# Routing from the unnormalised scaled residual during the output projection, and six expert buffers released early

## The edit

The logits and the transposes use `xs`, the new residual times its scale, before normalisation. A token's norm factor multiplies its logits, and later its gathered row (`hg_scaled`); the shift enters as a second product of the router's weights (`lgb`), as a per-feature bias where `xp` is written, and as a difference of the two shifts (`delta`) for the context tokens. `x1_sums` puts the logits and the transposes behind the chunks of the output projection on TensorE; GpSimd adds up seven of the eight squared tiles, and the sum over features is three narrow products. Two expert buffers are released after the second residual tile and four more after the fifth. The expert mask is ranked before the weights of the experts are known, and the weights are gathered after the packing. Packing uses three PSUM banks instead of two, and the products that put results back come in pairs. At the start, one slot of input-projection weights is loaded ahead of the last two modulation slots, and its two chunks are done between them.

```diff
-SLOTS = [("mod", j) for j in MOD_FIRST]
-SLOTS += [("uf", 0), ("uc", 0), ("mod", 8), ("uc", 1), ("mod", 9), ("mod", 10)]
+SLOTS = [("mod", j) for j in MOD_FIRST[:6]] + [("uf", 0)] + [("mod", j) for j in MOD_FIRST[6:]]
+SLOTS += [("uc", 0), ("mod", 8), ("uc", 1), ("mod", 9), ("mod", 10)]
...
-H2_BY_POOL = (1, 4, 6)
...
-                        sp.wait_ge(h2_turned, NT)
+                        sp.wait_ge(xs_turned, 2 * NT)
...
-            pool.memset(sel_eT[:].rearrange("p a n -> p (a n)").bitcast(F32), 0.0).then_inc(m_done, RING_M)
-            pool.memset(y_hi[:].bitcast(F32), 0.0)
-            pool.memset(y_lo[:].bitcast(F32), 0.0).then_inc(y_ready, 1)
-            for k in H2_BY_POOL:
-                pool.wait_ge(h2_scaled, k + 1)
-                for a, b, which in SEG:
-                    ins = pool.tensor_scalar(h2T[:, k, a:b], h2T[:, k, a:b], scale2[:, k, which:which + 1],
-                                             modT[:, 24 + k, which:which + 1], ALU.mult, ALU.add)
-                ins.then_inc(h2_ready_pool, 1)
...
+            for k in range(1, KT - 1):
+                pool.wait_ge(sq_ready, k + 1)
+                if k >= 2:
+                    pool.wait_ge(ssq_step, k - 1)
+                pool.tensor_tensor(sqsum[:], sq[:, 0, :] if k == 1 else sqsum[:], sq[:, k % 2, :], ALU.add).then_inc(ssq_step, 1)
+                if k in (1, 4):
+                    wait_lo(pool, last_chunk(WO0 - 1) if k == 1 else PRE_CH - 1)
+                    pool.memset(fin[:], 0.0).then_inc(m_done, 2 if k == 1 else 4)
+            pool.wait_ge(chunk_done, PRE_CH)
+            pool.memset(sel_eT[:].rearrange("p a n -> p (a n)").bitcast(F32), 0.0).then_inc(m_done, RING_M - 6)
...
-            act.wait_ge(ssq_step, KT)
-            act.activation(rstd[:], ps[:, 0, 0:N], ACT.Sqrt, bias=eps_t[:, 0:1], scale=1.0 / D).then_inc(std_ready, 1)
-
-            for k in range(KT):
-                if k in H2_BY_POOL:
-                    continue
-                act.wait_ge(h2_scaled, k + 1)
-                for a, b, which in SEG:
-                    ins = act.activation(h2T[:, k, a:b], h2T[:, k, a:b], ACT.Identity, scale=scale2[:, k, which:which + 1],
-                                         bias=modT[:, 24 + k, which:which + 1])
-                ins.then_inc(h2_ready, 1)
...
+            act.wait_ge(ssq_step, KT - 1)
+            act.activation(rt[:, 0, 40:43], ps[:, 3, S_COL:S_COL + 2 * NT:2], ACT.Sqrt, bias=eps_t[:, 0:1], scale=1.0 / D)\
+                .then_inc(std_ready, 1)
...
+            def seg_part():
+                act.activation(hg[:], delta[:], ACT.Copy, scale=cmb[:, C_SEG:C_SEG + 1]).then_inc(seg_shift, 1)
+
+            def cmb_copy(nx):
+                act.wait_ge(weighted, nx)
+                act.activation(cmb[:], ps[:, 7, 0:CX], ACT.Copy).then_inc(cmb_ready, 1)
+                act.wait_ge(cmb_ready, nx)
+                seg_part()
+
+            def hg_high(nx):
+                act.wait_ge(hg_full, nx + 1)
+                act.activation(hg_hi[:], hg[:], ACT.Copy).then_inc(hg_hi_ready, 1)
...
-            dve.wait_ge(x1_ready, KT)
+                dve.wait_ge(x1_ready, n + 1)
+                for a, b, which in SEG:
+                    ins = dve.tensor_scalar(xs[:, n, a:b], xT[:, n, a:b], scale2[:, n, which:which + 1], None, ALU.mult)
+                ins.then_inc(xs_ready, 1)
+                if n == 0:
+                    dve.tensor_tensor(dl[:], modT[:, 24:32, 0], modT[:, 24:32, 1], ALU.subtract)
+                    dve.tensor_scalar(rt[:, 0, 48:48 + EPG], iota_s[:, P - EPG:P], -1.0, float(P), ALU.mult, ALU.add)
+                if n == 5:
+                    for t in range(NT):
+                        ht_low(0, t)
+                if n == 6:
+                    dve.wait_ge(logits, 1)
+                    dve.tensor_copy(lg[:].rearrange("p t g -> p (t g)"), ps[:, 0, 0:108]).then_inc(lg_part, 1)
+            split_to(PRE_CH)
+            dve.wait_ge(logits, 2)
+            dve.wait_ge(gr_in, 64)
+            link(dve.tensor_tensor(lgb[:], ps[:, 2, 0:2 * (GROUPS + NE)].rearrange("p (a g) -> p a g", a=2),
+                                   b_gr[:].rearrange("p (a g) -> p a g", a=1).to_broadcast([P, 2, GROUPS + NE]), ALU.add))
+            dve.wait_ge(lg_part, 1)
+            dve.wait_ge(logits, 3)
+            link(dve.tensor_tensor(lg[:].rearrange("p t g -> p (t g)"), lg[:].rearrange("p t g -> p (t g)"), ps[:, 0, 108:216], ALU.add))
             dve.wait_ge(std_ready, 1)
-            link(dve.reciprocal(rstd[:], rstd[:]))
-            for k in range(KT):
-                dve.tensor_tensor(h2T[:, k, :], xT[:, k, :], rstd[:], ALU.mult).then_inc(h2_scaled, 1)
-            split_to(PRE_CH)
-
-            dve.wait_ge(logits_turned, 1)
-            dve.wait_ge(gr_in, 64)
+            link(dve.reciprocal(cx[:, :, C_R:C_R + 1], rt[:, 0, 40:43].rearrange("p (t a) -> p t a", a=1)))
             for t in range(NT):
-                ins = dve.tensor_tensor(lg[:, t, :], ps[:, 2, 36 * t:36 * t + 36], b_gr[:], ALU.add)
+                ins = dve.scalar_tensor_tensor(out=lg[:, t, :], in0=lg[:, t, :], scalar=cx[:, t, C_R:C_R + 1],
+                                               in1=lgb[:, min(t, 1), :], op0=ALU.mult, op1=ALU.add)
...
+            ht_low(1, 0)
             dve.wait_ge(ranks, 1)
-            link(dve.tensor_copy(rk[:], ps[:, 3, 0:12].rearrange("p (t g) -> p t g", t=NT)))
-            link(dve.tensor_copy(tot[:], ps[:, 3, 16:28].rearrange("p (t g) -> p t g", t=NT)))
-            for t in range(1, NT):
-                link(dve.tensor_tensor(rk[:, t, :], rk[:, t, :], tot[:, t - 1, :], ALU.add))
-                link(dve.tensor_tensor(tot[:, t, :], tot[:, t, :], tot[:, t - 1, :], ALU.add))
-            dve.wait_ge(consts_ready, 9)
-            link(dve.tensor_tensor(rk[:], rk[:], goff[:].rearrange("p (a g) -> p a g", a=1).to_broadcast([P, NT, GROUPS]),
-                                   ALU.add))
+            dve.wait_ge(consts_ready, 11)
+            link(dve.tensor_tensor(rk[:], ps[:, 2, 256:268].rearrange("p (t g) -> p t g", t=NT),
+                                   goff[:].rearrange("p (a g) -> p a g", a=1).to_broadcast([P, NT, GROUPS]), ALU.add))
...
+            def hg_scaled(nx, bank=6):
+                dve.wait_ge(gathered, nx + 1)
+                dve.wait_ge(seg_shift, nx + 1)
+                dve.scalar_tensor_tensor(out=hg[:], in0=ps[:, bank:bank + 2, :].rearrange("p a n -> p (a n)"),
+                                         scalar=cmb[:, C_R:C_R + 1], in1=hg[:], op0=ALU.mult, op1=ALU.add).then_inc(hg_full, 1)
+
+            def hg_low(nx):
                 dve.wait_ge(hg_hi_ready, nx + 1)
-                dve.tensor_tensor(hg_lo[:], ps[:, bank:bank + 2, :].rearrange("p a n -> p (a n)"), hg_hi[:].bitcast(F32),
-                                  ALU.subtract).then_inc(hg_ready, 1)
-
-            def mask_e(nx):
-                dve.wait_ge(cmb_ready, nx + 1)
-                dve.tensor_scalar(mask[:], cmb[:], 0.0, None, ALU.is_gt).then_inc(mask_ready, 1)
+                dve.tensor_tensor(hg_lo[:], hg[:], hg_hi[:].bitcast(F32), ALU.subtract).then_inc(hg_ready, 1)
...
+            dve.tensor_tensor(cx[:, :, C_MASK:C_R], o1[:], o2[:], ALU.add).then_inc(comb_ready, 1)
             dve.tensor_tensor(rt[:, :, 20:21], rt[:, :, 17:18], rt[:, :, 16:17], ALU.subtract).then_inc(exp_gap, 1)
-            link(dve.tensor_tensor(e_sel[:], o1[:], o2[:], ALU.add))
-            for t in range(NT):
-                ins = dve.tensor_tensor(m32[:, t, :, :], og[:, t, :].rearrange("p (g a) -> p g a", a=1).to_broadcast([P, GROUPS, EPG]),
-                                        e_sel[:, t:t + 1, :].to_broadcast([P, GROUPS, EPG]), ALU.mult)
-            link(ins)
...
+            dve.tensor_tensor(cx[:, :, 0:EPG], o1[:], o2[:], ALU.add).then_inc(comb_ready, 1)
+            dve.wait_ge(comb_ready, 1)
             link_item = link
             select_e(0, 3)
+            hg_scaled(0, 5)
+            hg_low(0)
+            for t in range(NT):
+                ins = dve.tensor_tensor(m32[:, t, :, :], og[:, t, :].rearrange("p (g a) -> p g a", a=1).to_broadcast([P, GROUPS, EPG]),
+                                        cx[:, t:t + 1, C_MASK:C_R].to_broadcast([P, GROUPS, EPG]), ALU.mult)
+            ins.then_inc(comb_ready, 1)
...
-            def ssq(n, bank):
-
-                pe.wait_ge(sq_ready, n + 1)
-                pe.matmul(ps[:, bank, 0:N], ones[:], sq[:, n % 2, :], start=n == 0, stop=n == KT - 1)\
-                    .then_inc(ssq_step, 1)
...
+            mod_turn(5)
+            pe.wait_ge(xn_out, KT)
+            pe.wait_ge(x_ready, KT)
+            wait_lo(pe, 0)
+            token_chunk(0, 4, range(2))
+            mod_slot(6)
+            token_chunk(0, 4, range(2, 4)).then_inc(chunk_done, 1)
+            mod_turn(6)
+            mod_slot(7)
+            wait_lo(pe, 1)
+            token_chunk(1, 4, range(1))
             mod_turn(7)
+            token_chunk(1, 4, range(1, 4)).then_inc(chunk_done, 1)
```

(134 more changed lines are left out.)

155 lines of the change are left out of this document (79 added, 76 removed).

## The computation

```python
x = x + mod[:, 2] * (merged @ w_out)
h2 = rms_norm(x, norm2_g) * (1 + mod[:, 4]) + mod[:, 3]
x = x + mod[:, 5] * hier_moe(h2, w_group, b_group, w_router, b_router, w1, w3, w2)

# hier_moe
gp = softmax(hf @ w_group + b_group); g_top, g_idx = top_k(gp, 1)
el = (hf @ w_router + b_router).reshape(n, MOE_GROUPS, EXPERTS_PER_GROUP)
ep = softmax(el of the group g_idx); e_top, e_idx = top_k(ep, 2)
wts = g_top * e_top / sum(e_top)
hid = silu(hf @ w1) * (hf @ w3) * comb   # comb: wts at the chosen experts, else 0
out = hid @ w2                            # summed over experts
```

## Where the time went without the edit

| what | value |
|---|---|
| median of 3 runs | 693.65 us (692.91 to 694.22) |
| the profiled execution | 695.11 us |
| its span in the trace | 693.4 us |
| busy: TensorE, VectorE, ScalarE, GpSimd | 625.4, 320.4, 211.2, 20.6 us |
| share of the chain that ended last: TensorE, VectorE, transfers, ScalarE | 81, 6, 5, 4 % |

### Its profile

How to read it: one execution, slowest core, us unless ns; L and a number is a source line. 1 busy time by engine, 2 the same in 40 slices (tenths; PEclk the granted TensorE clock), 3 DMA queues, 4 the chain that set the end, 5 groups by cost and what they waited for, 6 DMA issues and landing times.

```text
span 693.4 us, 9187 instructions
## 1 busy us (share of the span) xinstructions
PE 625.4 (90%) x3479; PEld 427.9 (62%) x3479; DVE 320.4 (46%) x677; ACT 211.2 (30%) x415; POOL 20.6 (3%) x29
## 2 busy tenths in 40 slices
PE   2879999978899999999996779999999999999864
PEld 1668878866899999899993444344343434343323
DVE  1562366975666666366524543323422242133125
ACT  4442333214445455234423221113012211121122
POOL 0000006000000000000004000000000000000000
PEclk9959999999999999999997779999999999999986
DMA  9996769978106505541005968999999999999902
GB/s 300 340 318 213 255 231 306 292 209 230 29 1 169 145 1 148 156 137 46 1 1 186 357 215 294 361 359 366 366 376 357 366 367 378 355 366 367 380 32 91
DMA packets 152542, 164.09 MB, mean 237 GB/s; under 512 B 10404, under 2 KB 140856, under 8 KB 152504
## 3 DMA queue, kind: packets, MB, share of 16 engines
q1 hardware_dynamic: 147560, 161.18, 71.2%
q10 hardware_dynamic: 4944, 2.39, 1.3%
HBM read 161.46 MB, written 2.10 MB: 236 GB/s over the span
## 4 chain that ended last, share of the span: by engine, by line
PE 81%; DVE 6%; DMA 5%; ACT 4%; issue 2%; SPq 1%; POOL 0%; DVEq 0%; ACTq 0%
PE ps L1820 16%; PE ps L1441 12%; PE ps L1442 11%; PE ps L1443 11%; PE ps L1842 8%; PE ps L1478 3%; PE ps L1803 2%; DMA raw<-w_mod 2%; DMA raw_m<-w 1%; PE ps L1793 1%; PE ps L1794 1%; PE ps L1775 1%; PE ps L1804 1%; ACT y_hi L890 1%; DMA x_tok<-x_sample 1%
## 5 line engine op out<-in xcount | busy, mean ns | idle before, releaser
L1441 PE MATMUL ps<-h_hi,w_hi 128*128 128x384 f32 x288 | 101.8, 353 | 5.1 <-ACT sq L803 4.7
L1442 PE MATMUL ps<-h_lo,w_hi 128*128 128x384 f32 x288 | 98.0, 340 | 0.0
L1443 PE MATMUL ps<-h_hi,w_lo 128*128 128x384 f32 x288 | 97.9, 340 | 0.0
L514 DVE TENSOR_TENSOR w_lo<-raw,w_hi 128x1024 fp32r<-128x1024 f32 (+1 forms) x66 | 71.2, 1092 | 39.4 <-ACT w_hi L504 38.6
L1820 PE MATMUL ps<-raw,xp 128*64 128x512 f32 x320 | 74.8, 601 | 0.2
L504 ACT ACTIVATE w_hi<-raw 128x1024 fp32r<-128x1024 f32 (+1 forms) x66 | 61.6, 947 | 27.1 <-DMA raw<-w_in 22.8
L1441 PEld LDWEIGHTS ps<-h_hi,w_hi 128*128 128x128 f32 x288 | 55.2, 192 | 11.5 <-issue 9.5
L1442 PEld LDWEIGHTS ps<-h_lo,w_hi 128*128 128x128 f32 x288 | 55.3, 192 | 0.6 <-issue 0.5
L1443 PEld LDWEIGHTS ps<-h_hi,w_lo 128*128 128x128 f32 x288 | 55.1, 191 | 0.0
L1842 PE MATMUL ps<-raw_o,hdT 128*64 128x512 f32 x96 | 44.8, 611 | 0.0
L1820 PEld LDWEIGHTS ps<-raw,xp 128*64 128x64 f32 x320 | 20.8, 136 | 36.3 <-issue 35.7
(11 more groups left out here) (306 smaller groups left out, 1086.2 us busy)
## 6 DMA issues: line engine op xcount, KB each, us to landing
raw<-w SPq DMA_DIRECT2D x80, 512.0 KB, 8.9
raw<-w_mod SPq DMA_DIRECT2D x24, 1024.0 KB, 9.4
raw_m<-w SPq DMA_DIRECT2D x32, 512.0 KB, 8.6
raw<-w_in SPq DMA_DIRECT2D x28, 512.0 KB, 6.6
raw_o<-w SPq DMA_DIRECT2D x12, 1024.0 KB, 10.9
raw_g<-w SPq DMA_DIRECT2D x8, 1024.0 KB, 9.8
raw<-w SPq DMA_DIRECT2D x8, 1024.0 KB, 10.3
raw<-w_in SPq DMA_DIRECT2D x7, 1024.0 KB, 9.0
```

The source lines that it names most:

```text
L514: eng.tensor_tensor(cut_chunk(w_lo, kind, i % SPLIT), raw_chunk(kind, s % RING, part), cut_chunk(w_hi, kind, i % SPLIT).bitcast(F32), ALU. ...
L1441: pe.matmul(out, a_hi, b_hi, start=start, stop=False)
L1442: pe.matmul(out, a_hi, b_lo, start=False, stop=False)
L1443: return pe.matmul(out, a_lo, b_hi, start=False, stop=stop)
```

## On the chip

Faster: a run takes 0.84% less time than it did.

| | kernel before | changed kernel |
|---|---|---|
| median, 5 runs each | 694.22 us (692.91 to 696.21) | 688.19 us (685.81 to 690.18) |
| ratio | | 0.9916, 95% interval 0.9893 to 0.9939 |
| profiled execution, and its span | 695.11, 693.4 us | 690.18, 688.2 us |

The changed kernel is 0.84% faster, 6 us, where 19 us were forecast. The profiled execution of the changed kernel is the slowest of its five.

What follows compares the result with a forecast made beforehand. TensorE mostly waits on a serial chain between output projection and experts: 16 us off there, 3 to 4 us at the start, projection and experts' stage unchanged. Sum about 19 us, so 674.5 us, range 669 to 681.

Steps and rivals of the forecast that it cites:

- wide steps: Behind the last residual tile: wide reciprocal, scaling and shifting, most logits, 13.7 us, with the transposes 17 us, leave the serial chain.
- small pieces: Same stretch: scaling the last tile, last two eighths of the logits and three narrow sums of squares return, about 3 us.
- the strip: End of output projection to first expert matmul, 44.5 us of one serial chain with TensorE mostly waiting: 16 us off.
- The projection keeps its length: Output projection: added sums and transposes replace the eight wide sums of squares, so its length should not change.
- The second half of the strip: Towards the experts: fewer rank and expert-choice steps and shorter low halves give some 3 us; scaling gathered tokens costs about 1.
- The start: Part of the input projection done while waiting for modulation weights: 3 to 4 us gained, more if the clock stays up.
- The experts' stage: TensorE's, 175.5 of 180 us busy; keeps its length if the ring starts full; releasing six buffers early gives no time itself.
- The way to end slower: TensorE waits 2.5 us before each of eight output-projection chunks, expert buffers late too: 697 us; chance of slower 0.03.

## Looking back

### Why the prediction was wrong

The forecast was 674.5 us; measured were 688.19 us, a gain of 6 us and not of 19 us.

**The main cause.** The step that failed is the one that priced what comes back on TensorE behind the last residual tile. The forecast took 17 us of wide steps off the stretch from that tile to the first rank product, and put "small pieces" of about 3 us back. The wide VectorE, GpSimd and TensorE steps did go. But the stretch went from 19.9 to 13.2 us and not to some 6 us, so about 10 us came back (an estimate: 13.2 us less the 2.9 us that 17 off 19.9 leave), and TensorE was busy for all of the 13.2 us. Two of its batches were not in the sum at all: the products of the shift with the router's weights, 3.72 us, and the spread of the difference of the two shifts, 3.41 us. Two were in it and too small: the last two eighths of the logits, 2.56 us, and the sums of squares, 2.52 us for twelve records. Two more terms failed with it, told below. In all, the strip from the last residual tile to the first expert product lost 5.7 us (44.6 to 38.8 us) where 16 us were forecast, and the output projection grew by 3.7 us where nothing was forecast, so the routing won 2 us.

With the 16 products of the shift made twice and nothing else changed, the kernel took 695.70 us and not 688.19 us, and the added products took 6.6 us: narrow TensorE products at this place set the end. What taking them away would win was not tried, and it need not be as much. The shift's batch runs partly while VectorE still scales the last tile, which is ready at 373.3 us; the batch held the next one up by about 2.1 us of its 3.7. The spread of the shift difference held the ranks up by 1.9 us: VectorE had the groups at 382.9 us, and the ranks started at 384.8 us. ScalarE uses what comes of it only from 390.4 us.

**Why a narrow product costs so much.** A record of 36 columns takes 0.12 us at full clock (4.33 us for 36) and 0.21 us at half clock (2.56 us for 12), and one of 2 columns 0.21 us as well (0.43 us for 2): the columns hardly count. What all these records have is a load of 128 columns of stationary data of their own, and from 375 to 385 us such loads were under way for all of the 10 us. That the load sets the price is argued from this; no run has the same products with a smaller load. The Trainium skill ("TensorE: Matmul & The Clock Gate", section "LDWEIGHTS (loading the stationary operand)") says that a weight load costs by its columns, whatever the contraction; an estimate by its formula is about 107 ns for 128 columns. The trace comes near it at full clock, with 0.12 us; at half clock it shows 0.21 us.

**The clock.** It was 0.73 in the strip before and 0.69 in the changed kernel, so TensorE was at its lower level, 1.2 GHz, for more than half of the strip in both. The narrow batch of six eighths of the logits is followed by a fall inside the busy output projection: the first wide products behind it take 0.32 us and not 0.17 us, in all seven traces that have the batch. The forecast named the clock only for the start.

**The projection keeps its length: wrong.** The logits, sums and transposes moved into it were set equal to the eight wide sums of squares that went. Six of those lay inside it, 0.65 us each, 3.9 us. The logits batch alone takes 4.33 us, the transposes 0.22 or 0.33 us behind each of five chunks and 0.90 us behind the batch, and the first wide products behind it lose 0.8 us at half clock: 7.6 us, so 3.7 us more, as measured. In all traces of the changed kernel and its variants the projection takes 41 us; it was 37.4 us before.

**The second half of the strip: wrong in sign.** Fewer rank steps and shorter low halves were to bring 3 us and the scaling of gathered tokens to cost 1 us. From the first rank product to the first expert product it went from 24.6 to 25.6 us. VectorE's low halves and its choice of experts, 9.5 us on the chain before, are no longer there as a block. In their place the chain has ranks of 2.2 us and not 0.45 us, products of 1.44 us for the scale and context flag of the gathered tokens, and the gather itself, 5.3 us at half clock. Behind the gather the scaling, high and low part of the gathered tokens are three steps in series (1.29, 1.06, 1.24 us) where one of 1.12 us stood. Ahead of them VectorE computes the experts' weights from 396.5 to 398.1 us. It had been idle for 3.3 us, waiting for an exponential of ScalarE that stood in program order behind a copy that waited for the gather.

**The start: right in size, for a reason only partly seen.** Forecast were 3 to 4 us, from doing part of the input projection while TensorE waits for modulation weights. With the old start put back the kernel took 691.69 us, 3.5 us more. Of the five traces with the new start, three have an unforeseen wait of TensorE for the tables of the Fourier mixing (2.5 to 2.8 us), and start the next slot of modulation weights at 64.7 to 66.0 us; with the old start it begins at 65.3 and 66.0 us. The two traces without the wait have it at 63.0 and 60.1 us. Further on, from 85 to 105 us, the clock is 1.00 with the new start and 0.91 with the old one. With the table loads issued earlier that slot began at 60.5 us, but an execution with these loads in their old place had 60.1 us, so that this wins time is not shown. That the size came out right is therefore in part luck.

**The experts' stage: right.** It was forecast to keep its length, and the early release of six buffers to give no time of its own. With all twelve released late the kernel took 687.38 us. With the paired products that put results back issued singly again, TensorE's weight loads waited 19.5 us and not 6.5 us, and the kernel took 688.32 us. From the first load into a freed buffer to the last load it is 228.2 to 230.7 us in all eight traces. That looks like a stage paced by its transfers (367 GB/s from 480 to 600 us in the changed kernel), but TensorE was busy for 119.25 of these 120 us, so the limit is not settled between the two.

**The way to end slower** that was named, 2.5 us at each of eight chunks with late buffers, did not happen: TensorE was busy for all of the projection's 41.1 us.

### What to carry to other kernels

When work is moved from VectorE to TensorE, count every batch of products, and count products and not columns: here each record with fresh stationary data cost 0.21 us at half clock, for 2 columns as for 36, and 0.12 us at full clock for 36. Take the price from rows at the clock that the stretch already shows; this strip was at the half level for more than half of its length before the change and after it. Look at what stands ahead in program order: here 8 products (16 records) whose result was needed only later held the ranks up by 1.9 us. And a buffer ring that fills earlier won nothing here: with the late release its last transfers ran until about 413 us, 1 us past the first expert product, and the end came no later.

### What the runs showed of the hardware that was not expected

The granted clock fell during work without a gap: TensorE was busy for all of the time from 350 to 375 us, and after 36 narrow records the next wide products took 0.32 us and not 0.17 us. In the changed kernel, from 375 to 385 us, TensorE was busy for 10.0 of 10 us at a clock of 0.50:

```profile
375.00:385.00 10.00, 10.00 (x50) 10.00 (x49) 2.89 (x13) 1.97 (x5) 0.00 (x0) 0.50 1.02 370
```

So in this stretch TensorE had no idle time, and the clock was at its lower level all the same. And executions of one kernel differ by several us: the five runs of the changed kernel lie 4.4 us apart. The early wait for the tables is not shown to be what spreads them, since the ten runs with the old start, whose trace does not have it, lie 6.9 us apart.
